# A projection chunk in the recurrence of an encoder trunk, moved from the first turned keys to the second sequence's own scores

## What was changed

One chunk of each head is no longer taken behind the first sequence's turned keys, but behind the second sequence's own scores. The number of chunks of each head and their order stay the same, so each chunk from there to the turned keys stands one place earlier among the slots. ScalarE, GpSimd and VectorE read the same table and move their parts with it.

```diff
             slots = [("kq", 0), ("kq", 1)] + [("lv", l, g) for l in range(LEVELS) for g in range(2)]
             slots += [("kt", 0), ("kt", 1), ("kv", 0), ("kv", 1), ("o", 0), ("o", 1)]
-            after = {("kt", 0): 1, ("kv", 1): 1}
+            after = {("kq", 1): 1, ("kv", 1): 1}
             after.update({slot: 2 for slot in slots if slot[0] == "lv" and slot[2] == 1})
             more = {("kv", 0): 1, ("kt", 1): 1, ("o", 0): 1, ("o", 1): 1}
```

## The computation

```python
def hgrn_direction(q, f_pre, v, lb):
    f = lbh + (1.0 - lbh) * jax.nn.sigmoid(f_pre)
    logf, kk = jnp.log(f), 1.0 - f
    ...
    def step(state, inp):
        b = jnp.cumsum(gc, axis=2)
        diff = jnp.where(mask, b[:, :, :, None, :] - b[:, :, None, :, :], -jnp.inf)
        scores = jnp.sum(qc[:, :, :, None, :] * kc[:, :, None, :, :] * jnp.exp(diff), axis=-1)
        o = (jnp.einsum('bhts,bhsv->bhtv', scores, vc)
             + jnp.einsum('bhtk,bhkv->bhtv', qc * jnp.exp(b), state))
        ...

def trunk(x, p, ...):
        h = rmsnorm(x, norm_mix_pre[i])
        z = h @ w_in[i]
        cq, ckv, kr, hq, hff, hfb, hi, hg = jnp.split(z, IN_SPLITS, axis=-1)
        a = rmsnorm(mla(cq, ckv, kr, ...), att_out_norm[i])
        r = hgrn2(hq, hff, hfb, hi, hg, ...)
        mix = jnp.concatenate([a, r], axis=-1) @ w_o[i]
        ...
```

## Baseline

| what | value |
|---|---|
| median of 3 runs | 1473.43 us (1471.68 to 1474.09) |
| profiled execution | 1472.97 us, span 1471.2 us |
| PE busy | 1445.2 us (98%) |
| DVE busy | 814.6 us (55%) |
| POOL busy | 659.2 us (45%) |
| ACT busy | 547.5 us (37%) |
| chain that ended last | PE 90%, DVE 4%, POOL 2%, issue 2%, ACT 2%, DMA 1% |

### Profiler output for the unedited kernel

How to read it: one execution, slowest core, us unless ns; L and a number is a source line. 1 busy time by engine, 2 the same in 40 slices (tenths; PEclk the granted TensorE clock), 3 DMA queues, 4 the chain that set the end, 5 groups by cost and what they waited for, 6 DMA issues and landing times.

```text
span 1471.2 us, 19030 instructions
## 1 busy us (share of the span) xinstructions
PE 1445.2 (98%) x7072; PEld 1181.9 (80%) x7072; DVE 814.6 (55%) x1110; ACT 547.5 (37%) x1024; POOL 659.2 (45%) x531
## 2 busy tenths in 40 slices
PE   6999999999999999999999999999999999999998
PEld 5888888878757778888888888888888888887876
DVE  6135554455676775157774855555545554445365
ACT  6223222234245555345324333332222323244352
POOL 4274536266100002456465654554544444454480
PEclk9999999999999999999999999999999999999999
DMA  5221110102240002524533221111111114623252
GB/s 200 65 65 38 28 42 24 26 24 70 55 96 1 1 1 101 179 86 150 174 127 98 89 65 51 51 50 51 45 49 57 51 58 143 200 87 115 87 171 79
DMA packets 91724, 115.94 MB, mean 79 GB/s; under 512 B 13680, under 2 KB 54640, under 8 KB 91120
## 3 DMA queue, kind: packets, MB, share of 16 engines
q1 hardware_dynamic: 91632, 114.72, 25.4%
HBM read 102.11 MB, written 10.49 MB: 77 GB/s over the span
## 4 chain that ended last, share of the span: by engine, by line
PE 90%; DVE 4%; POOL 2%; issue 2%; ACT 2%; DMA 1%; SPq 0%; DVEq 0%; POOLq 0%; ACTq 0%
PE ps L50 24%; PE ps L52 23%; PE ps L51 23%; PE ps L1546 4%; PE ps L1564 4%; PE ps L912 3%; PE ps L1554 2%; PE ps L1401 1%; PE ps L1005 1%; PE ps L959 1%; PE ps L944 1%; POOL wy_low L1314 1%; POOL y_stat L1810 0%; PE ps L956 0%; PE ps L1000 0%
## 5 line engine op out<-in xcount | busy, mean ns | idle before, releaser
L1314 POOL TENSOR_TENSOR wy_low<-w_raw,wy_high 128x512 fp32r<-128x512 f32 x230 | 328.0, 1427 | 367.7 <-ACT wy_high L1295 367.5
L1295 ACT ACTIVATE wy_high<-w_raw 128x512 fp32r<-128x512 f32 x230 | 145.0, 631 | 397.1 <-PE ps L52 386.1
L50 PE MATMUL ps<-wy_high,hid_high 128*128 128x512 f32 x512 | 199.4, 389 | 1.7 <-POOL wy_low L1314 1.0
L52 PE MATMUL ps<-wy_high,hid_low 128*128 128x512 f32 x512 | 199.2, 389 | 0.0
L51 PE MATMUL ps<-wy_low,hid_high 128*128 128x512 f32 x512 | 199.2, 389 | 0.0
L1972 DVE TENSOR_TENSOR total<-total,ps 128x512 f32<-128x512 f32 x184 | 124.5, 687 | 96.3 <-PE ps L52 96.3
L363 POOL TENSOR_TENSOR wx_low<-w_raw,wx_high 128x512 fp32r<-128x512 f32 (+1 forms) x64 | 85.0, 1335 | 143.8 <-ACT wx_high L464 143.8
L50 PE MATMUL ps<-a_high,wy_high 128*128 128x512 f32 x352 | 137.5, 391 | 0.0
L52 PE MATMUL ps<-a_high,wy_low 128*128 128x512 f32 x352 | 137.0, 389 | 0.0
L51 PE MATMUL ps<-a_low,wy_high 128*128 128x512 f32 x352 | 137.0, 389 | 0.0
L50 PEld LDWEIGHTS ps<-wy_high,hid_high 128*128 128x128 f32 x512 | 96.1, 188 | 22.0 <-POOL wy_low L1314 1.2
(11 more groups left out here) (234 smaller groups left out, 2981.6 us busy)
## 6 DMA issues: line engine op xcount, KB each, us to landing
w_raw<-in_w_up SPq DMA_DIRECT2D x88, 256.0 KB, 2.7
w_raw<-in_w_down SPq DMA_DIRECT2D x88, 256.0 KB, 2.6
w_raw<-in_w_in SPq DMA_DIRECT2D x62, 256.0 KB, 2.8
w_raw<-in_w_o SPq DMA_DIRECT2D x32, 256.0 KB, 2.7
w_raw<-in_w_ple_gate SPq DMA_DIRECT2D x32, 256.0 KB, 2.6
x_tile<-in_x SPq DMA_DIRECT2D x8, 512.0 KB, 7.1
x_res<-in_x SPq DMA_DIRECT2D x8, 512.0 KB, 5.4
keep_x<-x_res SPq DMA_DIRECT2D x8, 512.0 KB, 4.0
```

The lines of the kernel that those rows point to most:

```text
L50: pe.matmul(out, stat_high, mov_high, start=start, stop=False)
L52: return pe.matmul(out, stat_low, mov_high, start=False, stop=stop)
L1295: act.activation(out, tile_raw(tile), ACT.Copy).then_inc(high_made, 1)
L1314: pool.tensor_tensor(low_tile, tile_raw(tile), high_tile.bitcast(F32), ALU.subtract).then_inc(low_made, 1)
```

## Forecast, written ahead of the run

The prediction took TensorE to bound the recurrence. It set a loss of 8.8 us against a gain of 6.0, net about 2.7 us slower, and forecast 1476.1 us, between 1473.0 and 1479.0.

## On the chip

Change in run time: +0.62%.

| | before | after |
|---|---|---|
| median | 1473.43 us (1471.68 to 1474.09) | 1482.27 us (1480.77 to 1484.2) |
| ratio, 95% interval | | 1.0062 (1.0051 to 1.0074) |
| profiled execution, span | 1472.97, 1471.2 us | 1480.77, 1479.0 us |

A forecast was written before the change was run, and what follows sets the result against it.

The forecast's parts named there:

- TensorE sets the pace, so short waits count in full: In the recurrence: TensorE, 98% busy, is the bound; what counts is which short waits a chunk hides or the shift creates.
- hides some 5.5 us of waiting behind the own scores: At level 0 of each head: a chunk covers TensorE's wait for VectorE, about 1.5, 1.5, 1.4 and 0.9 us.
- A late weight split in the last head: In the last head: the moved chunk also covers perhaps 0.5 us of waiting for a late weight split.
- The second turned (transposed) keys wait 0.65 us for the copies of the first: Between the turned keys: without the chunk, TensorE waits about 0.65 us in each of four heads, 2.6 in all.
- Units on the same banks meet: 1.3, 1.0 and 3.9 us: Slid chunks wait for their banks: q of head 3 1.3 us, b after f 1.0, second gate unit 3.9.
- its way to a time that isn't slower: At the shared banks: ScalarE serves evictions once banks are full, leaving some 3 us of bank waits, giving 1470.5 us.

## Review

### Why the prediction was wrong

The direction was right, slower, but 1476.1 us was forecast with a range up to 1479.0, and the kernel took 1482.27 us. The main cause of the outcome is that the slid chunks make units that share PSUM banks follow each other directly, worst the two gate units of the last head. There TensorE idles 3.7 us and then runs its next chunk partly at half clock, 4.16 us in place of 2.84. With the last head alone put back, the loss fell from 0.62% (0.51 to 0.74) to 0.16% (0.07 to 0.26), from 9.1 to 2.4 us.

Point by point:

- **TensorE sets the pace, so short waits count in full.** Right. It is 98% busy before and after, and everything behind the recurrence took 1078.6 and 1078.4 us: what the heads lose, the kernel loses.
- **The chunk (12 matmuls of the projection) hides some 5.5 us of waiting behind the own scores.** This step failed. Behind the own scores come seven levels of 16 matmuls each. The forecast read the 2.89 us of level 0, beside 1.95 of another level, as a wait for VectorE. With the chunk in front there is no wait and the matmuls still span 2.82 us; in the last head of the kernel before they had spanned 2.89 us without any idle time ahead of them. From the own scores to level 1 head 2 grew by 12.77 - 10.81 = 1.96 us (237.31 to 250.08 after, 236.81 to 247.62 before), for a chunk that takes 2.83 there: 0.9 us hidden. The other heads hid 0.8, 0.9 and 0.3, so 2.8 us in all in place of 5.5. The rest is level 0's own time, 2.52 us against 1.70 of level 3. When the kernel before was made to read level 0's queries in runs of 64 elements, level 0 took 1.77 us in head 2, and the kernel 0.23% less (0.14 to 0.33), 3.4 us; in its trace level 0 is 3.0 us shorter over the four heads, while other waits and the clock moved as well. The Trainium skill, "Advanced Engine Details and Errata", section "SBUF Cachelines", says that accesses to SBUF need at least two hits on a line of 16 bytes, and that a different line at each access costs time. This trace agrees: single float32 elements that jump between two rows cost 2.52 us, runs of two in level 1 cost 1.83 (181.60 to 183.43), and runs of eight 1.70 (350.63 to 352.33).
- **A late weight split in the last head gives back perhaps 0.5 us.** It gave more: that wait, 1.05 us, is gone.
- **The second turned (transposed) keys wait 0.65 us for the copies of the first.** Right: 0.72 us, in each of four heads, 2.9 us. It uses up the 2.8 us hidden. Where only the first two heads were changed, the kernel stood at 1.0007 (0.9997 to 1.0016) of the time before.
- **Units on the same banks meet: 1.3, 1.0 and 3.9 us.** Right in kind, and near in the waits: 1.4 at q behind the latent unit and 1.0 at b behind f, both in head 2, and 3.7 at the second gate unit in head 3. But the 3.9 us were the whole delay, with the chunk's end set by VectorE's fourth product. That product ended at 360.90, and the chunk only at 363.19: the stretch from level 3 to level 4 grew by 5.3 us.
- **What was not in the sum: the clock.** This is the second step that failed: the sum has no term for it. TensorE came out of the 3.7 us wait at 1.2 GHz, with matmuls 0.43 us apart in place of 0.23, and the chunk took 4.16 us. With 15 matmuls put into the wait it took 2.84 us at full clock: 1.3 us that belong to the wait, as far as one trace of each shows it. The Trainium skill, "TensorE: Matmul & The Clock Gate", section "HAM oscillation — how this bites in real kernels", tells of waits between groups of matmuls after which the next group starts at half rate; the trace agrees, with a granted clock of 0.50 from 359 to 361 us.

Measured between the starts of the same groups of matmuls, the 7.8 us by which the span grew add up. From the own scores to level 1 the four heads grew by 8.5 us in all, and between the two turned keys they shrank by 7.5. So the moved chunk itself cost 1.0 us, where the forecast had it give 2.9 (5.5 hidden, less 2.6 of key waits): its old place gave back only 1.88 us in each head. The three stretches in which banks meet grew by 1.6, 1.3 and 5.3 us, 8.2 in place of 6.2, and 1.3 of them are the clock. The stretch with the weight split shrank by 1.4 in place of 0.5. The remaining pieces come to 0.1 us. So of the 5 us that the forecast was short of the trace, 3.9 lie in the moved chunk and 2.0 in the banks, less 0.9 of the weight split.

The forecast's own sums are a little off: 1.5 twice, 1.4 and 0.9 are 5.3 and not 5.5, and 8.8 less 6.0 is 2.8. With 3 us of bank waits left, its way to a time that isn't slower would give 1473.4 + 2.6 + 3 - 6.0 = 1473.0 us, and not 1470.5.

The other executions of the changed kernel took 1.2 to 3.4 us more than the profiled one. A half-clock stretch behind the one-column sums of the last head, worth 1.5 to 3.2 us, stands in three of the six traces, but not in those of before and after, so whether it explains the difference stays open.

The way in which the time might not have risen, that ScalarE would serve the full banks at once, did not come about: ScalarE's list has two weight copies, and in the last head the eight diagonal copies, ahead of the sigmoids. They started at 357.58 us, and TensorE had been done with the banks since about 355.3.

### What to carry to other kernels

A filler that moves in a fixed sequence slides everything behind it: before moving one, list which neighbours then share buffers with nothing between them, and what the engine that frees the buffers has queued ahead. Before a long group of matmuls is called a wait, divide its length by its count and look at the same group where nothing stands in its way: a length that stays without any wait points to how the operand is read, and changing that read alone tests it. Price a wait of TensorE of several microseconds with the slow start behind it, here 3.7 us of idle time and another 1.3.

### What the runs showed of the hardware that was not expected

- A moving operand of single float32 elements, alternately from two rows, made 128x128 matmuls stand 158 ns apart (2.52 us for 16) in place of 106 (1.70 us). Runs of two cost nearly nothing, 114 ns (1.83 us).
- The clock can fall without a wait. Behind 32 matmuls of one column each, with TensorE busy all the time, the granted clock was 0.50 from 339 to 342 us in the trace with the last two heads put back, and 16 matmuls took 3.31 us in place of 1.79. In the trace with 15 matmuls put into the long wait it was 0.50 there from 344 to 346 us, and in the one with level 0 reading longer runs from 333 to 339 us. The kernel before, the changed one and the one with the last head put back ran the same sums at full clock in their profiled executions. What decides it stays open.
